# A third buffer for q, k, v of the mLSTM chunks, and an earlier load for two of them

**Trace summary.** One profiled execution on the slowest core, in us unless ns is written; L12 is line 12 of the kernel. 1 busy time (PEld: TensorE's weight loads), 2 busy tenths in 40 slices (PEclk: granted clock), 3 DMA queues, 4 the chain that ended last, 5 costly groups with the idle time before them and its releaser, 6 DMA issues.

```text
span 2908.3 us, 44710 instructions; the slowest of 8 cores (2889.6 to 2908.3 us)
## 1 busy us (share of the span) xinstructions
PE 2627.9 (90%) x16693; PEld 1514.5 (52%) x16693; DVE 1484.2 (51%) x1957; ACT 964.5 (33%) x1934; POOL 190.8 (7%) x307
## 2 busy tenths in 40 slices
PE   6899999998778899788778789899999999999996
PEld 5455555554355565455445545455555555566663
DVE  7563666544356656444355533366666666611114
ACT  2361346532245555333334322222222222300001
POOL 5000000000000000000000000000000000000000
PEclk8899999999889999999889999999999999999998
DMA  9373564478854433578898767534434444155445
GB/s 238 62 164 53 118 134 90 69 199 225 226 128 93 88 87 83 143 217 227 238 218 190 187 155 172 135 70 72 77 70 70 70 72 74 35 123 93 102 82 159
DMA packets 129451, 371.46 MB, mean 128 GB/s; under 512 B 33316, under 2 KB 56492, under 8 KB 117054
## 3 DMA queue, kind: packets, MB, share of 16 engines
q0 software_dynamic: 42048, 152.37, 31.5%
q1 hardware_dynamic: 76534, 197.31, 22.0%
q10 hardware_dynamic: 10656, 18.91, 2.3%
HBM read 426.43 MB, written 94.46 MB: 179 GB/s over the span
## 4 chain that ended last, share of the span: by engine, by line
PE 72%; DMA 12%; DVE 8%; issue 3%; ACT 2%; SPq 1%; DVEq 0%; ACTq 0%
PE ps L512 38%; PE ps L1063 11%; PE ps L523 10%; DVE arena L1467 5%; DMA s_ssd<-arena 4%; PE ps L782 3%; DVE arena L1470 3%; PE ps L952 2%; DMA s_C<-arena 2%; DMA arena<-vsp 1%; PE ps L621 1%; DMA arena<-st_C 1%; DMA arena<-st_ssd 1%; DMA arena<-xfull 1%; DMA hms<-arena 1%
## 5 line engine op out<-in xcount | busy, mean ns | idle before, releaser
L512 PE MATMUL ps<-arena 128*128 128x512 bf16 (+3 forms) x6816 | 1133.6, 326 | 15.4 <-ACT arena L1415 12.0
L512 PEld LDWEIGHTS ps<-arena 128*128 128x128 bf16 x6816 | 572.7, 98 | 562.7 <-issue 29.2
L1470 DVE SCALAR_TENSOR_TENSOR arena<-arena,pps 128x1184 f32<-128x1184 f32 (+4 forms) x341 | 441.0, 1304 | 232.6 <-ACT arena L1428 82.0
L1467 DVE TENSOR_TENSOR arena<-arena 114x456 bf16<-114x456 f32 (+15 forms) x407 | 388.0, 974 | 320.4 <-ACT arena L1267 113.9
L523 PE MATMUL ps<-arena 128*114 128x512 bf16 (+2 forms) x2208 | 521.1, 388 | 3.8 <-ACT halo_s L1216 2.1
L523 PEld LDWEIGHTS ps<-arena 128*114 128x114 bf16 (+2 forms) x2208 | 285.4, 132 | 189.0 <-issue 22.4
L1467 DVE TENSOR_TENSOR arena<-arena,ps 128x384 f32<-128x384 f32 (+4 forms) x185 | 158.4, 870 | 377.6 <-PE ps L1063 235.5
L2066 POOL DMA_DIRECT2D arena<-wu x290 | 153.6, 530 | 2645.3 <-PE ps L512 1066.7
L1063 PE MATMUL ps<-arena 128*128 128x384 bf16 x1980 | 321.9, 326 | 0.0
L1467 DVE TENSOR_TENSOR arena<-ps,arena 128x1026 f32<-128x1026 f32 (+8 forms) x256 | 198.3, 804 | 223.5 <-PE ps L512 72.7
L1063 PEld LDWEIGHTS ps<-arena 128*128 128x128 bf16 x1980 | 193.7, 98 | 128.0
(11 more groups left out here) (243 smaller groups left out, 2010.5 us busy)
## 6 DMA issues: line engine op xcount, KB each, us to landing
arena<-wu POOLq DMA_DIRECT2D x290, 512.0 KB, 5.8
arena<-st_ssd SPq DMA_DIRECT2D x16, 1024.0 KB, 7.6
s_ssd<-arena SPq DMA_DIRECT2D x16, 1024.0 KB, 11.3
arena<-st_C SPq DMA_DIRECT2D x16, 1024.0 KB, 8.0
s_C<-arena SPq DMA_DIRECT2D x16, 1024.0 KB, 10.2
arena<-xres SPq DMA_DIRECT2D x16, 577.0 KB, 11.1
h1s<-arena SPq DMA_DIRECT2D x16, 577.0 KB, 10.5
arena<-h1s SPq DMA_DIRECT2D x16, 577.0 KB, 5.9
```

What stands on the lines that cost most here:

```text
L512: m = e.matmul(bank(b0 + si)[:, 0:n], lhsT=w[:, kc * 128:kc * 128 + 128], rhs=src[:, kc, o:o + n], start=kc == 0, stop=kc == KC - 1)
L1467: return e.tensor_tensor(out=out, in0=a, in1=b, op=op).then_inc(s_dve, dve(*ev))
L1470: return e.scalar_tensor_tensor(out=out, in0=a, scalar=s, in1=b, op0=op0, op1=op1).then_inc(s_dve, dve(*ev))
```

**Old kernel.**

| | before |
|---|---|
| time, median of 3 | 2913.16 us (2905.82 to 3165.13) |
| the profiled execution's own time | 2909.86 us |
| span of its slowest core | 2908.3 us (cores 2889.6 to 2908.3) |
| mean granted TensorE clock of the cores | 0.958 to 0.967 |
| TensorE matmul busy | 2627.9 us (90%) |
| VectorE busy | 1484.2 us (51%) |
| ScalarE busy | 964.5 us (33%) |
| chain that ended last | PE 72%, DMA 12%, DVE 8% |

**Computes.**

```python
z, xBC, dt_raw, q, k, v, i_raw, f_raw, o_raw = jnp.split(rmsnorm(h, norm1_w) @ w_in, IN_SPLITS, axis=-1)
...
def step(carry, inp):            # mLSTM, one chunk
    Cp, npv, mp = carry
    qc, kc, vc, ic, fc = inp
    ...
    W = jnp.exp(Dm - m_t[:, :, None]) * jnp.einsum('bthd,bshd->btsh', qc, kc)
    num = jnp.einsum('btsh,bshv->bthv', W, vc) + wi[..., None] * jnp.einsum('bthd,bhdv->bthv', qc, Cp)
    den = jnp.sum(W, axis=2) + wi * jnp.einsum('bthd,bhd->bth', qc, npv)
    h = num / jnp.maximum(jnp.abs(den), jnp.exp(-m_t))[..., None]
    ...
    C_new = dec[..., None, None] * Cp + jnp.einsum('bsh,bshd,bshv->bhdv', sc, kc, vc)
    n_new = dec[..., None] * npv + jnp.einsum('bsh,bshd->bhd', sc, kc)
    return (C_new, n_new, m_new), h
...
y_ml = jax.nn.sigmoid(o_raw) * h_ml
h = h + jnp.concatenate([y_ssd, y_ml], axis=-1) @ w_out
h = h + (jax.nn.silu(gate) * val) @ w_down
```

**Modification.** There are three sets of q, k, v buffers; the third lies in weight slots 6 and 7. While the first sixteen `p` units load, the ring has six slots, and units in slots 6 and 7 after them wait until chunk 6 has been used. A chunk's load in p1 is issued once the chunk three before it has been used. Chunk 0 is loaded during o (at sample sequence 13, after the units in slots 6 and 7 have been used), chunks 1 and 2 at the start of p1. In the v projection the sample's tile comes first in each column block. The sample's load stands ahead of the store of the SSD state (`p_ssd`); the step `kt` on VectorE waits for that store, because `ksal` for chunk 9 has moved onto the place of the SSD state. The load of the mLSTM norm weight (`mnw`) stands behind the load of the first sample state.

```diff
-NRING, NRING_DN = 8, 3
+NRING, NRING_P1, NRING_DN = 8, 6, 3
...
-    s_ = name_[1] % NRING_DN if name_[0] == "dn" else n_ % NRING
+    s_ = name_[1] % NRING_DN if name_[0] == "dn" else name_[1] % NRING_P1 if name_[0] == "p" and name_[1] < 16 else n_ % NRING
...
+VCOL = [9, 0, 1, 2, 3, 4, 5, 6, 7, 8]
...
-    if c < 7:
-        st.append(("ml", c + 2))
+    if c < 6:
+        st.append(("ml", c + 3))
...
-        qc = [f2(1024).rearrange("p (h t) -> p h t", h=8) for _ in range(2)]
-        kc_ = [f2(1024).rearrange("p (h t) -> p h t", h=8) for _ in range(2)]
-        ksal, WT = ([f2(1024), v] for v in (ksal1, WT1))
+        qc0, ksal0, kc0, WT0 = f2(1024), f2(1024), f2(1024), f2(1024)
+        qc = [v.rearrange("p (h t) -> p h t", h=8) for v in (qc0, f2(1024))]
+        kc_ = [v.rearrange("p (h t) -> p h t", h=8) for v in (kc0, f2(1024))]
+        ksal, WT = [ksal0, ksal1], [WT0, WT1]
...
-        ks = [vb(SB0 + 4096, 1024), vb(SB0 + 10240, 1024)]
+        ks = [vb(SB0 + 4096, 1024), vb(SB0 + 6144, 1024)]
...
+        qc.append(vb(RG + 4096 * 6, 1024).rearrange("p (h t) -> p h t", h=8))
+        kc_.append(vb(RG + 4096 * 6 + 2048, 1024).rearrange("p (h t) -> p h t", h=8))
+        v_c.append(vb(RG + 4096 * 7, 2048))
...
+        def mset(c):
+
+            return 1 if c == 9 else (2, 0, 1)[c % 3]
...
-                    cbk, c = n // 10, n % 10
+                    cbk, c = n // 10, VCOL[n % 10]
...
                 elif st[0] == "kt":
+                    e.wait_ge(s_pst, at["p_ssd"])
                     ksal_of(9)
...
+                if name[0] == "p" and name[1] >= 16 and s >= NRING_P1:
+                    e.wait_ge(s_pe, at["nu", 6, 1])
+                    e.wait_ge(s_pe, at["cu", 6, 3])
                 e.dma_start(out=ring[s], in_=wu[src]).then_inc(s_w[s], n_w[s]("w", name))
...
             e.wait_ge(s_dve, at["S_add", 8, 1])
+            for i in range(3):
+                e.wait_ge(s_stg[i], at["q_st", 81 - (81 - i) % 3])
+            e.wait_ge(s_pe, at["yi", 8, 1])
+            e.wait_ge(s_pe, at["py", 8, 7])
+            e.wait_ge(s_pe, at["su", 8, 1])
+            ml_load(9)
             e.dma_start(out=p_ssd, in_=Sst).then_inc(s_pst, n_pst("p_ssd"))
             for i in range(3):
                 e.wait_ge(s_stg[i], at["q_st", 87 - (87 - i) % 3])
-            e.wait_ge(s_pst, at["p_ssd"])
-            e.wait_ge(s_pe, at["yi", 8, 1])
-            e.wait_ge(s_pe, at["py", 8, 7])
             e.wait_ge(s_dve, at["ybf", 8])
             e.wait_ge(s_pe, at["yt", 8, 1])
...
-            e.dma_start(out=mnw, in_=mnw_d.partition_broadcast(128)).then_inc(s_mnw, n_mnw("mnw"))
             for st in O_STEPS:
                 if st[0] == "ml":
-                    ml_load(9)
+                    continue
                 elif st[0] == "cl":
                     C_load(st[1])
+                    if st[1] == 0:
+                        e.dma_start(out=mnw, in_=mnw_d.partition_broadcast(128)).then_inc(s_mnw, n_mnw("mnw"))
                 elif st[0] == "ms" and st[2] % 2:
...
                     else:
+                        if q == 13:
+                            for k in ("o", 8), ("o", 9):
+                                e.wait_ge(s_pe, at["w_used", k])
+                            ml_load(0)
                         e.wait_ge(s_dve, at["cadd", q, 3])
...
                     e.wait_ge(s_pe, at["cus", 15, 3])
-                    ml_load(0)
+                    ml_load(1)
                     e.wait_ge(s_CSo[0], at["CS_out", 15])
                     xr_load(1)
                     og_load(0)
-                    ml_load(1)
+                    ml_load(2)
                     xr_load(2)
...
                 elif st[0] == "ml":
                     c = st[1]
-                    e.wait_ge(s_pe, at["nu", c - 2, 1])
-                    e.wait_ge(s_pe, at["cu", c - 2, 3])
+                    e.wait_ge(s_pe, at["nu", c - 3, 1])
+                    e.wait_ge(s_pe, at["cu", c - 3, 3])
                     ml_load(c)
```

More of the change, by code:

```diff
@@ L430, in build_nc @@
         s_z = sem("z_in"); s_snw = sem("snw_in"); s_mnw = sem("mnw_in")
-        s_qk = [sem("qk_in%d" % i) for i in range(2)]; s_og = [sem("og_in%d" % i) for i in range(2)]
+        s_qk = [sem("qk_in%d" % i) for i in range(3)]; s_og = [sem("og_in%d" % i) for i in range(2)]
         s_xr = [sem("xres_in%d" % i) for i in range(3)]; s_h1 = [sem("h1_out%d" % i) for i in range(3)]
@@ L445, in build_nc @@
         n_zst, n_ob = ([Count(at, 16) for _ in range(n)] for n in (4, 5))
-        n_qk, n_og = ([Count(at, 16) for _ in range(2)] for _ in range(2))
+        n_og = [Count(at, 16) for _ in range(2)]
+        n_qk = [Count(at, 16) for _ in range(3)]
         n_hm, n_hmo, n_h2 = ([Count(at, 16) for _ in range(4)] for _ in range(3))
@@ L788, in pe_prog @@
                     n, hf = st[1:]
-                    cbk, c = n // 10, n % 10
+                    cbk, c = n // 10, VCOL[n % 10]
                     if hf == 0:
                         e.wait_ge(s_act, at["v_ev", n - 3] if n >= 3 else at["qk_ev", QK_SEGS - 3 + n])
-                    tok_tile("v", cbk, xnT, 3 + OT[c], LT[c], bank(n % 3), c == 0, c == 9, range(8 * hf, 8 * hf + 8))
+                    tok_tile("v", cbk, xnT, 3 + OT[c], LT[c], bank(n % 3), n % 10 == 0, n % 10 == 9, range(8 * hf, 8 * hf + 8))
                     if hf:
@@ L883, in kq @@
                     h = 4 * hf + j
-                    m = e.matmul(bank(b)[0:L, j * L:j * L + L], lhsT=kc_[c % 2][:, h, 0:L], rhs=qc[c % 2][:, h, 0:L], start=True, stop=True)
+                    m = e.matmul(bank(b)[0:L, j * L:j * L + L], lhsT=kc_[mset(c)][:, h, 0:L], rhs=qc[mset(c)][:, h, 0:L], start=True, stop=True)
                 m.then_inc(s_pe, pe("kq", c, hf))
@@ L889, in kt @@
                 for h in range(8):
-                    m = e.transpose(bankb(7)[0:L, h * 128:(h + 1) * 128], kc_[c % 2][:, h, 0:L], identb)
+                    m = e.transpose(bankb(7)[0:L, h * 128:(h + 1) * 128], kc_[mset(c)][:, h, 0:L], identb)
                 m.then_inc(s_pe, pe("kt", c))
@@ L971, in pe_prog @@
                     c = st[1]
-                    e.wait_ge(s_qk[c % 2], at["qk_in", c])
+                    e.wait_ge(s_qk[mset(c)], at["qk_in", c])
                     if c:
@@ L995, in pe_prog @@
                         np_ = bank(4 + j // 2)[0:L, (j % 2) * 256:(j % 2) * 256 + 256]
-                        e.matmul(np_, lhsT=WT[par(c)][0:L, h * L:h * L + L], rhs=v_c[c % 2][0:L, h * 256:(h + 1) * 256], start=j % 2 == 0, stop=False)
-                        e.matmul(np_, lhsT=qc[c % 2][:, h, 0:L], rhs=Csc[hf][:, j * 256:j * 256 + 256], start=False, stop=j % 2 == 1)
+                        e.matmul(np_, lhsT=WT[par(c)][0:L, h * L:h * L + L], rhs=v_c[mset(c)][0:L, h * 256:(h + 1) * 256], start=j % 2 == 0, stop=False)
+                        e.matmul(np_, lhsT=qc[mset(c)][:, h, 0:L], rhs=Csc[hf][:, j * 256:j * 256 + 256], start=False, stop=j % 2 == 1)
                         e.matmul(bank(6)[0:L, h:h + 1], lhsT=WT[par(c)][0:L, h * L:h * L + L], rhs=onesb[0:L, :], start=True, stop=False)
-                        m = e.matmul(bank(6)[0:L, h:h + 1], lhsT=qc[c % 2][:, h, 0:L], rhs=nsc[:, c % 2, h:h + 1], start=False, stop=True)
+                        m = e.matmul(bank(6)[0:L, h:h + 1], lhsT=qc[mset(c)][:, h, 0:L], rhs=nsc[:, c % 2, h:h + 1], start=False, stop=True)
                     m.then_inc(s_pe, pe("nu", c, hf))
@@ L1009, in pe_prog @@
                         h = 2 * i + j
-                        m = e.matmul(bank(2)[:, j * 256:j * 256 + 256], lhsT=ksal[par(c)][0:L, h * 128:(h + 1) * 128], rhs=v_c[c % 2][0:L, h * 256:(h + 1) * 256], start=True, stop=True)
+                        m = e.matmul(bank(2)[:, j * 256:j * 256 + 256], lhsT=ksal[par(c)][0:L, h * 128:(h + 1) * 128], rhs=v_c[mset(c)][0:L, h * 256:(h + 1) * 256], start=True, stop=True)
                     m.then_inc(s_pe, pe("cu", c, i))
@@ L1285, in act_prog @@
                     else:
-                        L = LT[n % 10]
+                        L = LT[VCOL[n % 10]]
                         e.activation(out=qst[m % 3][0:L, :], in_=bank(n % 3)[0:L, :], func=AF.Copy).then_inc(s_act, act("v_ev", n))
@@ L2136, in sp_prog, with ml_load @@
             z_load(9)
+            def ml_load(c):
+                r = mset(c)
+                L, o = LT[c], OT[c]
+                e.dma_start(out=qc[r][:, :, 0:L], in_=qks[0, :, :, o:o + L]).then_inc(s_qk[r], n_qk[r]())
+                e.dma_start(out=kc_[r][:, :, 0:L], in_=qks[1, :, :, o:o + L]).then_inc(s_qk[r], n_qk[r]())
+                for r0, r1 in cut(L):
+                    e.dma_start(out=v_c[r][r0:r1, :], in_=vsp[c, r0:r1, :]).then_inc(s_qk[r], n_qk[r]("qk_in", c))
             for st in QKV_STEPS:
```

**Forecast.** Waits on loads at three places were taken to stand on the path of o and p1, with DMA nearly full besides. Terms 5 + 3 + 10 - 3 = 15 us gained gave 2895 us, range 2882 to 2909.

**Effect.** Change in run time: -0.32%.

| | before | after |
|---|---|---|
| time, median of 16 | 2913.06 us (2905.82 to 3255.9) | 2901.69 us (2896.99 to 3047.27) |
| ratio after to before | | 0.9968, 95% interval 0.9961 to 0.9975 |
| spans of the 8 cores, profiled execution | 2889.6 to 2908.3 us | 2875.5 to 2899.7 us |

The ratio leaves out disturbed executions (those that reach past 3000 us). The change makes the kernel 0.32% faster, some 9.3 us of 2910; the forecast was 15.

A forecast was written before the change was run, and what follows sets the result against it.

The forecast's parts named there:

- The six slots cost nothing: In p1: six weight slots cost 0 us, since no weight load stands in the chain of waits; a unit lasts three projections.
- The sample's earlier load is worth 5 us at the start of o: Start of o: q, k, v load issued about 15 us earlier gains only 5 of TensorE's 14.36 us wait.
- 3 of the 18 us at the start of p1 remain as gain: Start of p1: the 18.34 us wait for chunk 0's keys goes, but VectorE's o gate wait leaves 3 us gained.
- 10 us from the late loads inside p1, through the earlier issue: Inside p1: three waits for late loads, 10.8 us, nearly all go with loads issued a chunk (some 25 us) earlier: 10 us.
- Chunk 0's load inside o costs 3 us: Inside o: chunk 0's load delays two or three state transfers, losing 3 us.

**Why the prediction held in its range and was wrong in its terms.**

The kernel became 9.3 us faster (0.32%), inside the range given, less than the 15 us named. The main cause: with the weight ring cut from eight slots to six and q, k, v loaded a chunk earlier, fewer transfers stood in front of those that TensorE was waiting for. By stage, as means of the eight cores in one execution: the v projection and the stage o together fell from 428.2 to 423.0 us, the stage p1 (first half of the output projection) from 250.6 to 241.1, and p2 (its second half) rose from 134.1 to 139.6. With the ring of six slots alone, and nothing else of the change, they took 420.5, 246.1 and 139.3 us. The third set of q, k, v buffers brings p1 from there to 241.1 (239.7 with the order at the start of o left as before). So the smaller ring, there only to make room for the third set, accounts for all of the gain in o, about half of that in p1, and all of the loss in p2. The ratio of the ring alone, 0.9983 (0.9965 to 1.0001), fits them but isn't by itself clear of no change, and that run was made on another chip, so the shares hold to a microsecond or so.

Point by point:

- *The six slots cost nothing.* This step failed. It looked only at whether TensorE waits for a weight unit. In these stages it never does, but the slots set when the units are issued. At the end of o's third column block two units go out and not four, and the state's store among them, which took 11.2 to 17.9 us by core to land (mean 12.9), took 5.9 to 11.9 (mean 8.8) with the ring alone. The next state's load waits for that store and TensorE for the load: a wait of 2.1 to 6.1 us on every core went to 0.4 or less, and the last quarter of o fell from 57.8 to 51.5 us. At the end of p1 three units go out together, ahead of the state's store, where it was one; the first load behind that store was issued 13.8 us after it against 9.6, and TensorE waited 2.8 to 4.8 us in p2, where it had not waited. With only the order of the slots altered so that one unit goes out there, p2 took 134.8 us. The Trainium skill says (Trainium Kernel Development and Optimization, Key Constraints) that DMAs issued from SyncE, ScalarE and GpSimd run on the same 16 DMA engines and interleave. These traces agree: SyncE's store of a state took 4 us longer, on the mean, where GpSimd issued four weight units around it and not two.
- *The sample's earlier load is worth 5 us at the start of o.* Wrong: with this part alone the ratio was 1.0000 (0.9986 to 1.0014) and v and o took 428.6 us against 428.2. The prediction cut 14 us to 5 because the norm weight, which VectorE needs, lands behind the load, the store and one state in full DMA. That reason was right and cut more than it said: the keys came 7.4 us earlier, the next step that needs VectorE 0.9. Whether a norm weight loaded earlier would save more wasn't tried.
- *3 of the 18 us at the start of p1 remain as gain.* Right in kind, and nearly in size. With chunk 0's load put back to the start of p1 the wait of 18 to 23 us was back on every core, and p1 took 242.8 us against 241.1, so it is worth 1.7 us, hardly more than the 1.4 between two runs that should agree in p1. In the changed kernel TensorE waits 22.75 us at the third projection, for a VectorE held by the o gate.
- *10 us from the late loads inside p1, through the earlier issue.* The waits did go, from 9.7 to 0.0 us (mean of the cores), but p1 without the early chunk 0 was only 7.8 us shorter than before (242.8 against 250.6). And 3.6 of the 9.7 go with the ring alone (6.1 left). GpSimd then issues nothing for 42 us in the middle of p1, and the wait that lay in that stretch, 1.4 to 3.4 us on every core before, was left on one core of eight; that the pause is the reason is read from the timeline and not tested. The third set takes the rest. The prediction put all of it down to the earlier issue.
- *Chunk 0's load inside o costs 3 us.* Too much: v and o took 423.0 us with it and 422.4 without.

By stage the prediction comes to 5 - 3 = 2 us gained up to the end of o, 3 + 10 = 13 in p1 and nothing in p2; measured were 5.2, 9.5 and a loss of 5.5. The sum of 15 missed two terms of about the same size and opposite sign, o's gain through the ring and p2's loss through it, and counted the sample's 5 us, which did not come. That the time fell within the range is in part luck: those errors partly cancel.

**What to carry to other kernels.**

The depth of a prefetch ring is also a schedule. Read from the issuing engine's own timeline how many loads go out together and what is stored or loaded just behind them; a ring that never makes TensorE wait for a weight can still hold up a store that frees a buffer, and through it the next load. When slots are permuted or shrunk, let a unit whose slot is free never stand behind one whose slot isn't in the issuing order. And a wait that is taken away is worth only its lead over the next one: here 20 us of waiting at the keys of the first chunk were worth 1.7, because TensorE then waited 22.75 us for the o gate.

**What the runs showed of the hardware.**

In the stage o a 1 MB store of a state took 12.9 us to land (mean of eight cores, 11.2 to 17.9) with two weight units of 512 KB ahead of it and two right behind, and 8.8 us (5.9 to 11.9) with only two, both behind it. The sample's load moved ahead of another 1 MB store left the stretch's DMA share and rate where they were (0.96 and 232 GB/s against 0.95 and 234). In the last quarter of o the kernel before moved 233 GB/s at a DMA share of only 0.79 on core 2 (1375.5 to 1433.4 us): DMA was not full on average there, and TensorE still waited for it, 5.7 us at one state whose load had to wait for a store that shared the engines with a burst of weights. After that wait the granted clock was 0.50, its lower level, for 10 us, and eight 128x512 matmuls took 3.62 us, where just before it they took 1.89.
